# Each head pair of a gated recurrence normalised and turned during the next pair's projections, with output products of the first pairs in the last pair's chain

**Profiler page.** One profiled execution on the slowest core, in us unless ns is written; L12 is line 12 of the kernel. 1 busy time (PEld: TensorE's weight loads), 2 busy tenths in 40 slices (PEclk: granted clock), 3 DMA queues, 4 the chain that ended last, 5 costly groups with the idle time before them and its releaser, 6 DMA issues.

```text
span 1658.7 us, 24723 instructions
## 1 busy us (share of the span) xinstructions
PE 1594.2 (96%) x9332; PEld 1381.7 (83%) x9332; DVE 1324.1 (80%) x1203; ACT 1009.6 (61%) x838; POOL 88.6 (5%) x43
## 2 busy tenths in 40 slices
PE   6998999989999999799999999999999999999997
PEld 6996899979899897688888888888888888888886
DVE  5675555568889896598888898888888988888887
ACT  5553433343444444377777777777777777777775
POOL 0000000004032130000000000000000000000000
PEclk9998999999999999699999999999999999999999
DMA  7252445553253234599999999999999999999992
GB/s 292 109 200 110 145 185 202 181 213 153 94 210 126 101 153 170 222 353 369 375 378 380 383 372 367 386 379 370 391 364 374 394 361 375 388 371 376 408 365 100
DMA packets 66235, 466.33 MB, mean 281 GB/s; under 512 B 7408, under 2 KB 7664, under 8 KB 11152
## 3 DMA queue, kind: packets, MB, share of 16 engines
q1 hardware_dynamic: 64224, 458.80, 71.5%
q0 software_dynamic: 1968, 6.95, 1.6%
HBM read 459.43 MB, written 6.29 MB: 281 GB/s over the span
## 4 chain that ended last, share of the span: by engine, by line
PE 60%; issue 34%; POOL 4%; DVE 1%; DMA 1%; ACT 0%; SPq 0%; POOLq 0%; DVEq 0%
PE ps L551 19%; PE ps L552 19%; PE ps L553 19%; POOL arena L1660 3%; PE ps L849 1%; DMA gain<-in_gains 1%; PE ps L801 0%; PE ps L837 0%; PE ps L739 0%; PE ps L894 0%; DVE split L1202 0%; PE ps L543 0%; PE ps L754 0%; DVE arena L1383 0%; PE ps L817 0%
## 5 line engine op out<-in xcount | busy, mean ns | idle before, releaser
L1202 DVE TENSOR_TENSOR split<-raw,split 128x2048 fp32r<-128x2048 f32 x373 | 861.1, 2313 | 182.9 <-ACT split L930 179.6
L930 ACT CAST split<-raw 128x2048 fp32r<-128x2048 f32 x373 | 712.5, 1911 | 295.3 <-PE ps L553 294.1
L551 PE MATMUL ps<-split,frarena 128*128 128x512 f32 (+1 forms) x1624 | 620.7, 382 | 1.2 <-DVE frarena L1553 1.2
L553 PE MATMUL ps<-split,frarena 128*128 128x512 f32 (+1 forms) x1624 | 614.1, 378 | 0.0
L552 PE MATMUL ps<-split,frarena 128*128 128x512 f32 (+1 forms) x1624 | 614.0, 378 | 0.0
L553 PEld LDWEIGHTS ps<-split,frarena 128*128 128x128 f32 x1624 | 305.0, 188 | 59.2
L551 PEld LDWEIGHTS ps<-split,frarena 128*128 128x128 f32 x1624 | 305.1, 188 | 57.7 <-issue 1.5
L552 PEld LDWEIGHTS ps<-split,frarena 128*128 128x128 f32 x1624 | 305.3, 188 | 55.6
L551 PE MATMUL ps<-hT,split 128*128 128x256 f32 x672 | 189.9, 283 | 7.6 <-DVE hT L1221 6.1
L552 PE MATMUL ps<-hT,split 128*128 128x256 f32 x672 | 188.4, 280 | 0.0
L553 PE MATMUL ps<-hT,split 128*128 128x256 f32 x672 | 188.3, 280 | 0.0
(11 more groups left out here) (213 smaller groups left out, 1258.3 us busy)
## 6 DMA issues: line engine op xcount, KB each, us to landing
raw<-in_moe_w_gate SPq DMA_DIRECT2D x96, 1024.0 KB, 6.1
raw<-in_moe_w_up SPq DMA_DIRECT2D x96, 1024.0 KB, 6.8
raw<-in_moe_w_down SPq DMA_DIRECT2D x88, 1024.0 KB, 6.6
raw<-in_w_kv SPq DMA_DIRECT2D x24, 1024.0 KB, 5.8
raw<-in_hgrn_w_in SPq DMA_DIRECT2D x16, 1024.0 KB, 5.4
cst<-in_moe_w_up SPq DMA_DIRECT2D x16, 1024.0 KB, 6.8
cst<-in_moe_w_down SPq DMA_DIRECT2D x16, 1024.0 KB, 5.1
raw<-in_dil_w_q SPq DMA_DIRECT2D x12, 1024.0 KB, 8.5
```

The source lines that it names most:

```text
L551: mm(out, stationary(0), moving(0), start=start, stop=False, **more)
L553: return mm(out, stationary(1), moving(0), start=False, stop=stop, **more)
L930: nc.scalar.copy(split[:, SPLIT_OF[n], 0, :], raw_of(n)).then_inc(hi_ready, 1)
L1202: v.tensor_tensor(split[:, s, 1, :], raw_of(n), split[:, s, 0, :].bitcast(F32), ALU.subtract).then_inc(split_ready, 1)
```

**Old kernel.**

| what | value |
|---|---|
| median of three runs | 1658.73 us (1658.2 to 1660.22) |
| the profiled execution | time 1660.62 us, span 1658.7 us |
| TensorE matmul busy | 1594.2 us, 96% of the span |
| VectorE busy | 1324.1 us, 80% |
| ScalarE busy | 1009.6 us, 61% |
| DMA | 466.33 MB, mean 281 GB/s |
| mean granted TensorE clock | 0.982 |

**Reference program.**

```python
def hgrn2_mixer(h, w_in, lower_bound, out_norm, w_out):
    q, f_logit, v, g = jnp.split(h @ w_in, 4, axis=-1)
    f = lb + (1.0 - lb) * jax.nn.sigmoid(f_logit)
    k = 1.0 - f
    ...
    b = jnp.cumsum(chunks(jnp.log(f)), axis=3)
    b_last = b[:, :, :, -1:, :]
    q_dec = q_c * jnp.exp(b)
    k_dec = k_c * jnp.exp(-b)
    k_end = k_c * jnp.exp(b_last - b)
    scores = jnp.where(causal, jnp.einsum("bhncd,bhnsd->bhncs", q_dec, k_dec), 0.0)
    o_intra = jnp.einsum("bhncs,bhnsv->bhncv", scores, v_c)
    kv_chunk = jnp.einsum("bhnsd,bhnsv->bhndv", k_end, v_c)
    ...
    _, states = lax.scan(step, state0, ...)      # S = decay * S + kv_chunk
    o_inter = jnp.einsum("bhncd,nbhdv->bhncv", q_dec, states)
    o = rms_norm(o_intra + o_inter, out_norm) * jax.nn.silu(g)
    return o.reshape(B, S, D_MODEL) @ w_out
```

**Change tried.**

- A pair's head outputs go to bank 5, all four in-chunk products first and then the six state products; gate projections go to bank 7 and odd chunk states to bank 4.
- Each pair is squared, its reciprocal roots computed and its heads scaled and gated in one step (`mixed_heads`) while the next pair's projections run. Its four transposes (`turn_mixed`) stand between the next pair's value and gate projections; high and low parts go to a buffer of their own (`mixedT_hg`).
- The loop body is shifted: it begins with a pair's transposes, scores and states and ends with the next pair's projections.
- In the last pair, the output product of the first pair stands between chunk states and head outputs, that of the second pair between head outputs and their transposes; the last two follow.
- On VectorE the splits `lo(HG_OUT + 2)` and `lo(HG_OUT + 3)` stand ahead of `mixed_lo(3, 6)`.

```diff
--- before.py
+++ after.py
@@ -230,7 +230,7 @@
         def chunk_kv(hh, n):
 
             c = (2 * hh + n // 2) * P if n % 2 == 0 else hh * P
-            return bank(6 + n % 2)[:, c:c + P]
+            return bank(4 if n % 2 else 6)[:, c:c + P]
 
         def cc(name):
             a, b = CONSTS[name]
@@ -276,8 +276,9 @@
         gate_hg = take(TT, 2 * P)
         square_hg = take(TT, 2 * P)
         lbound = sb("lbound", [P, 4, KT])
-        ossq = sb("ossq", [P, 4, TT, 2])
-        orstd = sb("orstd", [P, 4, TT, 2])
+        ossq = sb("ossq", [P, TT, 2])
+        orstd = sb("orstd", [P, TT, 2])
+        mixedT_hg = carve(frarena)(2, KT, S)
 
         take = carve()
         silu_ff = take(2, S)
@@ -363,9 +364,8 @@
         kv_ready, states_ready, g_sigmoid = sem("kv_ready"), sem("states_ready"), sem("g_sigmoid")
         f_softplus, f_logsig, g_softplus, g_logsig = (sem(n) for n in ("f_softplus", "f_logsig", "g_softplus", "g_logsig"))
         o_ready, o_squared, o_gated = sem("o_ready"), sem("o_squared"), sem("o_gated")
-        orstd_ready = sem("orstd_ready")
-
-        mixed_ready = sem("mixed_ready")
+        orstd_ready, o_summed = sem("orstd_ready"), sem("o_summed")
+
         mixed_transposed = [sem("mixed_transposed0"), sem("mixed_transposed1")]
         mixedT_hi = [sem("mixedT_hi0"), sem("mixedT_hi1")]
         mixedT_ready = [sem("mixedT_ready0"), sem("mixedT_ready1")]
@@ -592,38 +592,11 @@
                         elif end:
                             last.then_inc(first_done, 1)
 
-            def mixer_projection(m, first, mixed_is_ready):
-
-                for tt in range(TT):
-                    pe.wait_ge(*mixed_is_ready[tt])
-                    for k in range(KT):
-                        b = 4 + 2 * tt + k // 4
-                        last = nc.tensor.transpose(bank(b)[:, (k % 4) * P:(k % 4 + 1) * P], mixed[:, tt, k * P:(k + 1) * P], ident)
-                        if k % 4 == 3:
-                            last.then_inc(mixed_transposed[m], 1)
-
-                def rows(j):
-                    take_load(first + j)
-                    return first + j, lambda w, k, tt: hT[:, w, 2 * j + k, tt * P:(tt + 1) * P]
-
-                pe.wait_ge(mixedT_ready[m], 2 * TT - 1)
-                output_rows([rows(0)], start=True)
-                output_rows([rows(1)])
-                pe.wait_ge(mixedT_ready[m], 2 * TT)
-                output_rows([rows(2), rows(3)], first_done=proj_out[m])
-
-
             pe.wait_ge(consts_in, 16)
             transposed_norm(0)
             pe.wait_ge(hT_ready[0], 2 * TT)
-            feature_major(0, HG, hT)
-
-            def head_pair(p):
-
-                feature_major(1, HG + 1, hT, p, 4)
-                token_major(2, HG + 2, hT, p, 4)
-                pe.wait_ge(o_gated, p + 1)
-                token_major(3, HG + 3, hT, p, 4)
+            def head_states(p):
+
                 pe.wait_ge(decayed, p * 2 + 2)
                 for hh in range(2):
                     for tt in range(TT):
@@ -651,26 +624,56 @@
 
                 pe.wait_ge(scores_hg_masked, p + 1)
                 pe.wait_ge(states_ready, p + 1)
+
+                def o(tt, hh):
+
+                    return bank(5)[:, (2 * tt + hh) * P:(2 * tt + hh + 1) * P]
+
                 for tt in range(TT):
                     for hh in range(2):
-                        o = bank(4)[:, (2 * tt + hh) * P:(2 * tt + hh + 1) * P]
-                        last = mm(o, scores_hg[:, hh, tt, :], v_hg[:, tt, hh * P:(hh + 1) * P], start=True, stop=False,
-                                  skip_group_check=True)
-                        for n in (2 * tt, 2 * tt + 1):
-                            if n == 0:
-                                continue
-                            q0 = CHUNK * (n % 2)
-                            last = mm(o[q0:q0 + CHUNK, :], qdec[:, hh, n * CHUNK:(n + 1) * CHUNK], states[:, hh, n - 1, :],
-                                      start=False, stop=(n % 2 == 1), skip_group_check=True)
+                        mm(o(tt, hh), scores_hg[:, hh, tt, :], v_hg[:, tt, hh * P:(hh + 1) * P], start=(tt + hh == 0), stop=False,
+                           skip_group_check=True)
+                for hh, n in ((0, 2), (0, 3), (1, 2), (1, 3), (0, 1), (1, 1)):
+                    q0 = CHUNK * (n % 2)
+                    last = mm(o(n // 2, hh)[q0:q0 + CHUNK, :], qdec[:, hh, n * CHUNK:(n + 1) * CHUNK], states[:, hh, n - 1, :],
+                              start=False, stop=(n % 2 == 1), skip_group_check=True)
                 last.then_inc(o_ready, 1)
 
+            def turn_mixed(p, b):
+
+                pe.wait_ge(o_gated, p + 2)
+                for hh in range(2):
+                    for tt in range(TT):
+                        last = nc.tensor.transpose(bank(b)[:, (2 * hh + tt) * P:(2 * hh + tt + 1) * P],
+                                                   mixed[:, tt, hh * P:(hh + 1) * P], ident)
+                last.then_inc(mixed_transposed[0], 1)
+
+            def hg_rows(j):
+
+                take_load(HG_OUT + j)
+                return HG_OUT + j, lambda w, k, tt: mixedT_hg[:, w, 2 * j + k, tt * P:(tt + 1) * P]
+
+            feature_major(0, HG, hT)
+            feature_major(1, HG + 1, hT)
+            token_major(2, HG + 2, hT)
+            token_major(7, HG + 3, hT)
             with pe.Fori(0, 3) as p:
-                head_pair(p)
+                head_states(p)
                 feature_major(0, HG + 4, hT, p, 4)
                 head_outputs(p)
-            head_pair(3)
+                feature_major(1, HG + 5, hT, p, 4)
+                token_major(2, HG + 6, hT, p, 4)
+                turn_mixed(p, 3)
+                token_major(7, HG + 7, hT, p, 4)
+            head_states(3)
+            pe.wait_ge(mixedT_ready[0], 3)
+            output_rows([hg_rows(0)], start=True)
             head_outputs(3)
-            mixer_projection(0, HG_OUT, [(mixed_ready, tt + 1) for tt in range(TT)])
+            output_rows([hg_rows(1)])
+            turn_mixed(3, 6)
+            rows2 = hg_rows(2)
+            pe.wait_ge(mixedT_ready[0], 4)
+            output_rows([rows2, hg_rows(3)], first_done=proj_out[0])
 
 
             transposed_norm(1)
@@ -936,16 +939,6 @@
                     nc.scalar.copy(dst[:, 0, 4 * q:4 * q + 4, tt * P:(tt + 1) * P],
                                    bank(b).rearrange("p (a b) -> p a b", a=4)).then_inc(hT_hi[n], 1)
 
-            def hi_mixed(m, first):
-
-                hi(first + 2)
-                for y in range(2 * TT):
-                    act.wait_ge(mixed_transposed[m], y + 1)
-                    nc.scalar.copy(hT[:, 0, 4 * (y % 2):4 * (y % 2) + 4, (y // 2) * P:(y // 2 + 1) * P],
-                                   bank(4 + y).rearrange("p (a b) -> p a b", a=4)).then_inc(mixedT_hi[m], 1)
-                hi(first + 3)
-                hi(first + 4)
-
             act.preload_act_table_set("natural_log_exp_and_others")
             act.wait_ge(consts_in, 16)
             inverse_norm(0, [(x_in[tt], 16) for tt in range(TT)])
@@ -971,47 +964,68 @@
                 act.wait_ge(f_logsig, p + 1)
                 a(decay_in, decay_in, ACT.Exp).then_inc(f_sigmoid, 1)
 
-            def head_pair(p):
+            def decays(p, n, t=0, per=0):
+
                 act.wait_ge(f_done, p + 1)
                 a(logf, forget, ACT.Ln).then_inc(f_log, 1)
-                hi(HG + 3, p, 4)
+                hi(n + 3, t, per)
                 act.wait_ge(b_done, p + 1)
                 a(eb, bsum, ACT.Exp)
                 a(enb, bsum, ACT.Exp, scale=-1.0).then_inc(b_exps, 1)
                 act.wait_ge(bdiff_done, p + 1)
                 a(eend, bdiff, ACT.Exp).then_inc(bend_exp, 1)
-                used(HG + 2, p, 4)
+                used(n + 2, t, per)
                 nc.scalar.copy(v_hg, bank(2).rearrange("p (a b) -> p a b", a=2)).then_inc(v_copied, 1)
-                hi(HG + 4, p, 4)
+
+            def gates(p, n, t=0, per=0):
+
+                hi(n + 4, t, per)
                 act.wait_ge(kend_transposed, p + 1)
                 nc.scalar.copy(kend_tok, bank(4).rearrange("p (a b c) -> p a b c", a=2, b=TT)).then_inc(kend_copied, 1)
-                used(HG + 3, p, 4)
-                softplus(gate_hg, bank(3).rearrange("p (a b) -> p a b", a=2)).then_inc(g_softplus, 1)
-                hi(HG + 5, p, 4)
+                used(n + 3, t, per)
+                softplus(gate_hg, bank(7).rearrange("p (a b) -> p a b", a=2)).then_inc(g_softplus, 1)
+                hi(n + 5, t, per)
                 act.wait_ge(g_logsig, p + 1)
                 a(gate_hg, gate_hg, ACT.Exp).then_inc(g_sigmoid, 1)
 
+            def head_rstd(p):
+
+                act.wait_ge(o_summed, p + 1)
+                own(a(orstd[:, :, :], ossq[:, :, :], ACT.Ln, bias=eps, scale=1.0 / P))
+                a(orstd[:, :, :], orstd[:, :, :], ACT.Exp, scale=-0.5).then_inc(orstd_ready, 1)
+
+            def mixed_hi(p, b):
+
+                act.wait_ge(mixed_transposed[0], p + 1)
```

(125 more changed lines are left out.)

**After the run.** Run time went down by 0.74%.

| | before | after |
|---|---|---|
| median | 1658.73 us | 1645.7 us |
| range of five runs | 1658.2 to 1660.22 us | 1644.61 to 1650.46 us |
| span of the profiled execution | 1658.7 us (time 1660.62 us) | 1643.4 us (time 1645.22 us) |

The ratio is 0.9926, with a 95% interval of 0.991 to 0.9941: the kernel is faster by 13.0 us. Both medians are of five runs.

A forecast was written before the change was run, and what follows sets the result against it. TensorE bounds the loop; in the fourth pair the engines take turns. That stretch falls from 39.6 to 28.1 us (11.5 less); after loop costs and 0.7 for clock, net 10.3 less: 1648.5 us, between 1646 and 1652.5.

The forecast's parts named there:

- the wait for the states: Fourth pair: TensorE's 3.65 us idle until VectorE chains the chunk states, to be filled by the first pair's 5.5 us product.
- Head outputs: Fourth pair, after the first pair's product: head outputs take about 2.7 us, from the loop's state products at full clock.
- What the loop gives back: Loop before the fourth pair: twelve transposes cost 1.8 us, of which shorter head outputs return about 1.3.
- The wait that stays: Before the last two products: TensorE waits 2.7 us for the turned heads' rest, done 8.8 us after the outputs.
- Clock behind that wait: Behind the remaining wait in the fourth pair: the granted clock may drop, costing 0 to 2 us, taken as 0.7.
- The four output products: Fourth pair's stretch: products of the first and second pairs at 5.5 us each, the last two together 11.1.
- The counter-case: Loop: VectorE's splits late by 4.5 us in three pairs, taking 13.5 back, ending about 1662 us; slower had chance 0.02.

**Why the prediction was right, and where its sizes were off.**

**The main cause.** The last head pair was a chain in which TensorE waited twice for the other engines and worked at half rate behind the waits. The change puts finished work of the first two pairs into these waits. From the fourth pair's chunk states to the end of the last output product the time fell from 39.60 to 27.04 us, by 12.56 us, where the kernel's median fell by 13.0. With both output products put back behind the chain, and all else as after, the stretch was 34.8 us and the kernel took 1654.4 us instead of 1645.7. So 7.75 us of the 12.56 are due to the place of the two products, and 4.8 to normalising, turning and ordering the heads otherwise. With only the first pair's product put back behind the head outputs, TensorE was idle for 3.65 us again, the head outputs took 3.55 instead of 2.07 us, and the stretch was 31.5 us.

**By kind of saving.** Of the 12.56 us, 6.2 are idle time of TensorE that went. About 3.7 are the granted clock: the head outputs took 5.44 us here and 3.10 us in the loop at a clock of 1.00, and with matmuls that nobody reads put into the two waits of the kernel before, its head outputs took 3.18 us and its sixteen transposes 2.30 instead of 3.66. The order of the head outputs is 1.0, and twelve transposes that left the chain are 1.7 at full clock; the four output products took 0.1 more. The granted clock was 0.50, the 1.2 GHz level, in the stretch behind the idle 3.65 us before the change, and 1.00 throughout the same place after it, where the engine was busy. By the Trainium skill, "TensorE: Matmul & The Clock Gate", section "What's actually happening", the throttled state is the default and activity releases it. The traces agree: only the unread matmuls set that run apart from the kernel before, and behind them the clock stayed at 1.00 where it had been 0.50.

**Direction and mechanism: right.** The prediction filled the wait for the states with the first pair's product, hid the normalisation under the second's, kept four transposes and one wait, and let the loop stay bound by TensorE. Each of these is in the trace. It said 10.3 us less, and 13.0 were measured. The fast end of its range, 1646 us, lay 0.3 us above the measured median of 1645.7, so the range was too high. Four of its sizes, below, were off in the same direction, which is why they did not cancel.

**Head outputs: too dear by 0.6 us in the chain.** The prediction took 2.7 us for the head outputs, from the 2.8 us over which the six state products of a loop pair ran before the change. That span had the in-chunk products of three blocks between the state products, so it did not price the new order, in which the state products run in one train of 1.1 us. The head outputs took 2.07 us.

**What the loop gives back: the sign was wrong.** The prediction set 1.8 us for twelve transposes against 1.3 us from the shorter head outputs, 0.5 us lost. Measured, a turn fell from 27.55 to 27.26 us, 0.9 us won in three. The transposes, with the rest of what the change does in the loop, cost about 0.75 us a turn, more than the 0.6 assumed. The head outputs returned 1.03 us a turn, more than twice the 0.43 assumed. With their old order put back alone, they took 3.10 instead of 2.07 us, a turn 28.30 us, and the kernel 1651.3 us, 5.6 us more than with the new order. In its profile 1.6 us of that come from a lower clock behind the wait that stays, and 4.1 from the order. The old order changes seven times between stationary operands of 128 and of 64 columns, the new one once; six changes fewer for 1.03 us are 0.17 us each on the mean. By the Trainium skill, "TensorEngine Tiling (Array Packing)", section "Key Properties", going from one tiling mode to another drains the engine. The traces agree as far as the time goes: the same matmuls took 1.03 us more with seven changes than with one. They do not show by themselves what fills that time. This is the term that the prediction mis-sized most: it counted on shorter head outputs and valued them at less than half.

**The wait that stays: too long by 0.7 us.** The prediction had the low part of the turned heads 8.8 us after the head outputs and a wait of 2.7 us; it came 8.1 us after them (135.73 to 143.81), and the wait was 2.04. The order of the steps was as foretold, with the two splits of 4.48 us ahead of the low part. Whether the wait goes when the low part stands ahead of the splits was not run. The four scaled heads took 1.12 us, and they were done 3.1 us after the head outputs, where 3.6 were allowed.

**Clock behind that wait: not seen in the median.** The prediction took 0.7 us for a clock lowered by that wait. The trace shows 1.00 there. Filling it with eight unread matmuls left the median at 1647.2 us, no better than 1645.7, with executions up to 7 us apart. In one other profile, that with the old output order, the same wait of 2.05 us was followed by a clock of 0.66 and 1.6 us of loss. So the term is not zero in every execution; how often it arises was not settled.

These four misses are 0.6 + 1.4 + 0.7 + 0.7 = 3.4 us in one direction. The four output products took 22.3 us where the prediction had 22.1, which takes 0.2 back, and the first pair began 0.7 us later in the profiled execution after. That leaves the 2.5 us between the predicted 10.3 and the 12.75 us by which the last output product ends earlier.

**The counter-case.** The prediction's strongest way to the other side was that VectorE's added work makes its splits late by 4.5 us in each turn of the loop, which would have ended at about 1662 us. TensorE shows no wait inside the turns, before or after. Between 60 and 120 us VectorE was busy for 44.3 us before and 47.1 after, so it had room for the added work.

**What to carry to other kernels.**

Where a chain across engines ends a stage, look for finished work of the earlier items that can stand in the waits, and price it by three things: the idle time, the half rate of the work behind it, and the work that leaves the chain. Read the clock's share by putting matmuls that nobody reads into the wait: the kernel before gained 3.2 us in the stretch by that alone. And group small matmuls by the shape of their stationary operand before anything is moved; in the loop this brought 3.1 us, more than the 2.2 us that the twelve transposes put into it cost.

**What the runs showed of the hardware that was not expected.**

- Alternating stationary operands of 128 and 64 columns cost 0.17 us a change on the mean at full clock (3.10 against 2.07 us for the same twenty matmul records, seven changes against one).
- The same pattern of idle time does not always give the same clock. A wait of 2.04 us was followed by a clock of 1.00 in one profile and one of 2.05 us by 0.66 in another; ahead of the feed-forward stage nearly equal idle times were followed by 0.53 and by 1.00. Stages that no edit touches differed by 2.7 us (feed-forward) and 2.9 us (routing) between two profiles, so a profile's span does not tell a gain of that size. The idle 3.65 us, in contrast, was followed by a lowered clock in each of the three profiles that had it.
